# Two down products ahead of the gates, and the next round's rows ahead of the last down product

**Trace summary.** How to read it: one execution, slowest core, us unless ns; L and a number is a source line. 1 busy time by engine, 2 the same in 40 slices (tenths; PEclk the granted TensorE clock), 3 DMA queues, 4 the chain that set the end, 5 groups by cost and what they waited for, 6 DMA issues and landing times.

```text
span 926.0 us, 14125 instructions
## 1 busy us (share of the span) xinstructions
PE 863.5 (93%) x5406; PEld 492.9 (53%) x5406; DVE 337.3 (36%) x809; ACT 213.6 (23%) x464; POOL 93.5 (10%) x110
## 2 busy tenths in 40 slices
PE   8999999999999999978778999989999999988775
PEld 6888888888843333322235555447973333333222
DVE  1521653433631111111053689983262111101105
ACT  4322233522211111111123123335121111111010
POOL 1400000000021111101100000000011111111110
PEclk9999999999999999999997999999999999999998
DMA  9972720595889998999999521043559998999995
GB/s 356 414 269 68 213 103 1 219 414 213 345 336 417 405 419 345 419 419 418 419 393 421 201 92 70 23 120 146 204 198 395 418 411 361 395 417 418 420 418 232
DMA packets 49730, 276.91 MB, mean 299 GB/s; under 512 B 11304, under 2 KB 11456, under 8 KB 20920
## 3 DMA queue, kind: packets, MB, share of 16 engines
q1 hardware_dynamic: 35472, 244.94, 65.7%
q0 software_dynamic: 13616, 30.02, 9.4%
q10 hardware_dynamic: 576, 1.05, 0.3%
HBM read 267.62 MB, written 31.66 MB: 323 GB/s over the span
## 4 chain that ended last, share of the span: by engine, by line
PE 66%; DMA 14%; SPq 8%; DVE 7%; issue 2%; ACT 2%; DVEq 0%; ACTq 0%
PE PS L1131 13%; DMA slot<-in_experts 13%; PE PS L700 13%; PE PS L1256 9%; SPq L457 8%; PE PS L1155 7%; PE PS L960 7%; PE PS L937 2%; PE PS L1109 2%; DVE X L1622 2%; PE PS L1275 2%; PE PS L1066 1%; PE PS L1097 1%; DVE YC L2099 1%; DMA HT<-in_x_feat 1%
## 5 line engine op out<-in xcount | busy, mean ns | idle before, releaser
L1131 PE MATMUL PS<-slot,XG 128*64 128x512 f32 x1024 | 233.6, 598 | 28.9 <-DMA slot<-in_experts 28.6
L1131 PEld LDWEIGHTS PS<-slot,XG 128*64 128x64 f32 x1024 | 69.3, 136 | 170.2 <-issue 137.6
L1952 DVE SCALAR_TENSOR_TENSOR hid_by_token<-PS,SC,SG 128x256 f32<-128x256 f32 x32 | 15.5, 484 | 348.5 <-ACT SG L1517 344.7
L700 PE MATMUL PS<-slot,HT 128*128 128x256 f32 x576 | 131.4, 383 | 1.0 <-ACT HT L1357 1.0
L1155 PE MATMUL PS<-slot,HID 128*64 128x512 f32 x512 | 116.6, 597 | 3.5 <-ACT HID L1522 3.5
L700 PEld LDWEIGHTS PS<-slot,HT 128*128 128x128 f32 x576 | 107.3, 190 | 19.2 <-ACT HT L1357 3.3
L1256 PE MATMUL PS<-HC,slot 128*128 128x384 f32 x256 | 88.9, 504 | 1.6 <-DVE HC L2048 1.6
L1256 PEld LDWEIGHTS PS<-HC,slot 128*128 128x128 f32 x256 | 49.0, 195 | 41.7 <-issue 11.8
L1517 ACT ACTIVATE SG<-PS,SC 128x256 f32<-128x256 f32 x32 | 15.2, 475 | 233.1 <-PE PS L1131 233.1
L1531 ACT ACTIVATE Y<-PS,SC 128x1024 f32<-128x1024 f32 x32 | 35.7, 1115 | 139.6 <-PE PS L1155 139.6
L1155 PEld LDWEIGHTS PS<-slot,HID 128*64 128x64 f32 x512 | 33.5, 137 | 60.4 <-issue 53.5
(11 more groups left out here) (308 smaller groups left out, 825.4 us busy)
## 6 DMA issues: line engine op xcount, KB each, us to landing
slot<-in_experts SPq DMA_DIRECT2D x192, 1024.0 KB, 16.1
slot<-in_w_pw SPq DMA_DIRECT2D x12, 1024.0 KB, 9.9
slot<-in_w_in SPq DMA_DIRECT2D x11, 1024.0 KB, 12.1
outs<-slot POOLq DMA_DIRECT2D x12, 512.0 KB, 10.1
slot<-outs SPq DMA_DIRECT2D x6, 1024.0 KB, 8.1
slot<-in_w_out SPq DMA_DIRECT2D x4, 1024.0 KB, 7.3
rows<-X POOLq DMA_DIRECT2D x6, 512.0 KB, 8.6
KTC<-in_k_past POOLq DMA_DIRECT2D x1, 2048.0 KB, 13.8
```

Source lines behind the costliest of these rows:

```text
L700: last = mm(PS[:, in_bank(n), 0:UCOL], HT[:, k, P * t:P * (t + 1)], w[:, k, :], start=k == 0, stop=k == KD - 1)
L1131: last = mm(PS[CAP * e:CAP * (e + 1), 2 + p % 2, :], XG[:, p % 2, k, CAP * e:CAP * (e + 1)], w[:, k % 2, e, :], start=k == 0, stop=k == KD ...
```

**Timings so far.**

- median of 3 runs: 925.65 us (924.63 to 926.55)
- profiled execution: 927.78 us, span 926.0 us
- busy PE: 863.5 us (93%)
- busy DVE, ACT, POOL: 337.3 (36%), 213.6 (23%), 93.5 (10%)
- chain that ended last: PE 66%, DMA 14%, SPq 8%, DVE 7%, issue 2%, ACT 2%
- gate and up products, L1131: 233.6 us busy, idle before 28.9, of it 28.6 for expert loads
- down products, L1155: 116.6 us busy, idle before 3.5
- moved by DMA: 276.91 MB, mean 299 GB/s
- expert loads: 192 of 1 MB, median 16.1 us from issue to landing

**Computes.**

```python
def hier_moe(h, w_grp, b_grp, w_rexp, b_rexp, w_gate, w_up, w_down):
    ...
    grp = jnp.argmax(g_logits, axis=-1)
    ...
    top_v, top_i = lax.top_k(e_sel, TOP_K)
    ...
    for g in range(N_GROUPS):
        a = jnp.einsum('nd,edf->nef', x, w_gate[g])
        u = jnp.einsum('nd,edf->nef', x, w_up[g])
        hid = jax.nn.silu(a) * u * gates[:, g, :, None]
        out = out + jnp.einsum('nef,efd->nd', hid, w_down[g]).astype(F32)
    ...

for l in range(DEPTH):
    ...
    xp = xp + hier_moe(rms_norm(xp, norm_ffn[l]), ...)
    xs = xs + hier_moe(rms_norm(xs, norm_ffn[l]), ...)
```

**Change tried.** For p = 7, 8 and 15 (counted from 0) the down product of pair p - 1 goes ahead of the gate and up products of pair p, on TensorE and with it `y_out` on ScalarE; before, only p = 15 had this order. The order of the loads stays. The transposes of the first rows of a following round (`rows_transposed` with `NP`) go ahead of the last pair's hidden transposes and down product, and VectorE's copy of them follows the last hidden product directly, ahead of the last index copy.

```diff
--- before.py
+++ after.py
@@ -91,6 +91,7 @@
     return NEEDED[n % HALF] + n // HALF * HALF
 
 
+DOWN_FIRST = (NP // 2 - 1, NP // 2, NP - 1)
 UNITS = NP + 2
 SENT = 16 * NP // 2
 EMPTY = 1024
@@ -1206,7 +1207,7 @@
                 with pe.Fori(0, n + 1) as w:
                     b, u = b0 + w * NP, u0 + w
                     for p in range(NP):
-                        if p == NP - 1:
+                        if p in DOWN_FIRST:
                             down(b, u, p - 1)
                         gate_up(b, u, p, 0)
                         if p == 0:
@@ -1214,17 +1215,15 @@
                             looked_up(b, u, 1, 1, slice(0, 4, 3))
                             looked_up(b, u, 2, 2, slice(0, 4))
                         gate_up(b, u, p, 1)
-                        if p + 1 < NP:
-                            rows_transposed(b, u, p + 1)
+                        rows_transposed(b, u, p + 1)
                         if p:
                             looked_up(b, u, p + 2, p + 2, slice(0, 4) if p + 2 < NP else slice(1, 3))
                         if p == NP - 3:
                             slots_transposed(u)
-                        if 1 <= p < NP - 1:
+                        if p and p not in DOWN_FIRST:
                             down(b, u, p - 1)
                         hidden_transposed(b, p)
                     down(b, u, NP - 1)
-                    rows_transposed(b, u, NP)
                 combined(b0 + (n * NP + NP), u0 + (n + 1))
                 if lay == 0:
                     x_transposed(1)
@@ -2000,8 +1999,7 @@
                     index_out(u, 2, 2, slice(0, 2), slice(0, 2))
                     for p in range(NP):
                         hidden(b, p)
-                        if p + 1 < NP:
-                            rows_out(b, p + 1)
+                        rows_out(b, p + 1)
                         if 1 <= p < NP - 2:
                             index_out(u, p + 2, p + 2, slice(0, 2), slice(0, 2))
                         elif p:
@@ -2013,7 +2011,6 @@
                             dve.wait_ge(S("sv_moved"), u + 1)
                         if p + 1 < NP:
                             onehot(u, p + 3)
-                    rows_out(b, NP)
 
                 def add_back(t):
```

**Estimate beforehand.** Weight loads were taken to set the pace in both expert stages (TensorE waits 28.6 us for them). 925.65 less 8.7 for the holes and 4.1 for the tail, with some 0.6 us kept for imperfect overlap, gave 913.5 us, range 911.5 to 918.5.

**Effect.** Run time went down by 1.3%.

| | before | after |
|---|---|---|
| median | 926.1 us (924.63 to 927.42, 4 runs) | 913.67 us (911.9 to 915.95, 4 runs) |
| ratio | | 0.9868, 95% interval 0.984 to 0.9895 |
| profiled execution, span | 927.78, 926.0 us | 915.95, 914.2 us |

What follows compares the result with a forecast made beforehand.

Steps and rivals of the forecast that it cites:

- a stop in the load stream is paid in full: Both expert stages: weight loads set the pace, so mid-stage standstills lose 4.1 and 4.6 us; closing both gains 8.7 us.
- The stop comes from slots: Middle of each expert stage: the load stream waits for pair seven's down product, ending at 786.4 behind seven us of gates.
- The tail: End of each expert stage: handling the never-coming round's rows before the last down product gains 2.1 and 2.0 us.
- The transposes ahead of the last down product: End of stage: row transposes put ahead of the hidden ones cost TensorE some 0.3 us, hidden by VectorE's queue.
- The hole of the second stage: Second expert stage, 781 to 793 us: loads flow at 258 GB/s against 418, losing 4.6 us; it should close.
- the 0.6 us kept for imperfect overlap: Whole kernel: allowance of some 0.6 us in the sum, for gains that do not overlap perfectly.
- The wait at each moved product: TensorE at each moved down product: gains a wait of about 0.9 us, where it has slack.
- The forecast's route to a slower end: Down product behind its own hidden transposes stalls TensorE, stream breaks elsewhere, end at 929 us; chance of slower 0.02.

**Why the prediction was right.**

The prediction said 913.5 us, the measured median is 913.67 us, 12.2 us less than before by the ratio. The main cause is that the stream of weight loads no longer stands still in the middle of each expert stage: 7.8 us of the 11.8 between the two traces. Most of the rest is VectorE's earlier start on the returned rows at the end of each stage, 2.0 us each. Point by point, with what held and what did not:

- **The main cause: a stop in the load stream is paid in full.** Before, the stream of expert weights ran at 303 GB/s for 15 us of the first expert stage and at 258 for 12 us of the second, against 418 around; that loses 4.1 and 4.6 us. After, 417 and 420 GB/s flow there, and the stages are shorter by 4.0 and 3.8 us from their first rows to their last gates, of 4.1 and 4.6 forecast. With the moved down products alone the kernel took 916.97 us, 10.1 us less than the 927.07 of before. With the order of the products untouched and the last loads of each half merely one place further on or back in the ring of slots, it took 921.5 and 933.25 us: the trace shows 1.4 and 1.5 us less, and 2.3 and 2.7 us more, in the two stages, and what the holes lose shrank and grew with them. So it is the stop, not the order as such, that costs.
- **The stop comes from slots, and both down products are needed.** A load can be issued only when the product that last read its slot is done. SyncE's longest wait for a down product was 20.5 us before and is 13.4 after; with the last loads one place back and the order untouched it was 26.0. The forecast said that the stream waits for the seventh pair's down product, and then, after six loads, for the eighth's. With only the first moved, the hole went from 781 to 793 us to 799 to 808 us and grew to 6.3 us: 929.33 us, slower than the 927.07 of before. With only the second moved the holes stayed and the time too: 926.63 us. A fix of the first stop alone exposes the next one.
- **The tail.** It was expected to give 2.1 us in the second stage and 2.0 in the first, because VectorE was held until 911.6 by copying rows for a round that does not come, while the first returned tile had landed at 909.5. After, VectorE's first addition starts 7.57 us after the start of the last gates in place of 9.57: 2.0 us. The 2.0 of the first stage came out as well (7.55 in place of 9.56), but by two shifts that were not forecast and nearly cancel: the first tile was issued 0.88 us behind the start of the last gates in place of 2.25, and took 6.6 us to land in place of 5.3. With this part alone the kernel took 924.4 us, 3.2 us less by the ratio; its trace has 1.9 us at the end and 1.1 us in the first stage, where the tile was issued later (2.84 us behind the last gates' start). The transposes ahead of the last down product, put at 0.3 us of TensorE's time, moved that product by 0.2 us (from 4.08 to 4.25 us behind the last gates' start).
- **What was a little off.** The hole of the second stage was sized at 4.6 us and gave 3.8; the 0.6 us kept for imperfect overlap covered it, as an allowance and not as a forecast of where it would be lost. The wait at each moved product was put at 0.9 us and was 1.27 us at the first (0.47 at the second), since ScalarE writes `Y` of the pair before ahead of the hidden copy. It fell on slack, as was said: TensorE still waited 7.8 us for loads later in that stage.
- **What the forecast did not see.** The moved products leave only the gates between a lookup and the rows that its gather brings, and TensorE waits for the gathered rows (`XGT`) once in each stage, 2.4 us in the first and 2.9 in the second. After the change this falls behind the two products at which the stream used to stop; from 787 to 806 us, around the wait, the stream runs at 416 GB/s, and TensorE still waits for loads later, so it falls on slack. With only the first product moved it fell ahead of the eighth pair's down product, for which the stream waited, at 799.1, with a granted clock of 0.73 and 0.70 behind it, and that product took 5.23 us in place of 3.63. The forecast's route to a slower end was a stall of TensorE at the moved product, behind its own hidden transposes, that breaks the stream elsewhere, with the end at 929 us. The kernel with one product moved did break elsewhere and did end at 929.33, but not by that stall, which was 1.27 us there and in the whole change alike; that the number agrees is luck.

Left open: with the down products alone, 3 of the 10 us are not in the trace, whose execution was the slowest of its four and had the lowest mean granted clock (0.989, the others 0.990 and 0.991). The time of one kernel does go with that clock: of 23 executions of the kernel before, the seven at 0.991 took 928.4 us (median) and the six at 0.995 took 926.2. But at that rate 0.002 of clock is worth about 1 us (an estimate), and it was 3.6 us slower than the next.

The undisturbed stretches of 12 us or more shown here lie between 412 and 420 GB/s. The Trainium skill gives two limits in "DMA: Bandwidth & Descriptors", section "Where 436 GB/s comes from": 435 GB/s for the ports into SBUF, and about 358 GB/s for the memory's side of a core, which it says is the one that binds in loads from HBM to SBUF. These are such loads, of one core that runs alone; they stay below the first figure and lie well above the second, so here the measurement decides, and nothing in the change made the stream itself faster, only its stops shorter.

**What to carry to other kernels.**

Where a prefetched stream sets the pace, look for a dip in its GB/s in the middle of a stage, work out its cost as time x (1 - rate/full rate), and ask which buffer's release ended it. Then ask at once which release comes next: six loads of room were some 15 us (6 x 1.05 MB at 418 GB/s), and a fix that ended the first stop alone ran into the second and lost 2 us. Work for a round that may not come is cheap where the engine that finishes would wait anyway (VectorE still waited 3.1 us for the first returned tile), and delays the end where it stands between that tile's landing and its addition (2.0 us here).

**What the hardware showed beside.**

The clock of TensorE at the start of the convolution differs from trace to trace. Ahead of it TensorE is partly idle, in the same way in both traces (busy for 1.75 of 5 us, from 481.3 to 486.3 before, and from 480 to 485 with the last places of the ring moved on by one, where all comes 1.3 us earlier). The granted clock then falls from 1.00 to 0.50, which is 1.2 GHz: before, from about 488.7 to 498.8 us, so that the convolution's products, which start at 493.0, run 5.8 us at half the clock; with the places moved on, from about 486.8 to 490.0, and its products start at 491.7 with the full clock. Two stretches of 5 us of the same two kernels, before first:

```profile
490.00:495.00 5.00, 3.45 (x9) 2.38 (x10) 2.89 (x8) 0.49 (x1) 0.00 (x0) 0.50 1.02 417
495.00:500.00 5.00, 5.00 (x11) 2.74 (x10) 2.04 (x4) 2.60 (x2) 0.00 (x0) 0.62 1.02 425
```

```profile
490.00:495.00 5.00, 3.45 (x11) 2.00 (x11) 4.06 (x8) 0.49 (x1) 0.00 (x0) 0.99 1.02 423
495.00:500.00 5.00, 5.00 (x17) 3.01 (x16) 0.70 (x2) 3.30 (x3) 0.00 (x0) 1.00 1.03 423
```

From VectorE's first write of `HC`, which the convolution's products read, to its first of `U`, their result, it took 14.90 us before, 14.78 after, and 12.03 us with the places moved on. The 2.9 us between the first and the last are half of the 5.8 us at half the clock. They are as much as the moved places gained in both expert stages (1.4 and 1.5 us), and the timed median alone cannot tell the two apart. That there are two levels, 1.2 and 2.4 GHz, and that recent activity chooses between them, is what the Trainium skill says in "TensorE: Matmul & The Clock Gate", section "What's actually happening"; the shares of 0.50 and 0.99 in the rows from 490 to 495 agree on the levels; why the fall came earlier in one trace, after the same work, no run shows.

After the change, a gather of one pair's rows took 8.3 us from issue to landing with the weight stream at full rate; behind a single block of gates of 7.1 us it does not hide. The Trainium skill says in "DMA: Bandwidth & Descriptors", section "Issuing engines are not separate DMA queues", that transfers started by different engines run on the same 16 DMA engines and interleave. The traces do not show the stream as what makes a gather long: before, the gather issued at 784.8, with the stream at 66 GB/s until 787 and 261 until 790, took 9.0 us, and so did the one issued at 797.1, with the stream at full rate. No run took the stream away for the whole of a gather.
